# Later loads on the SyncE queue, and the SiLU gates computed on GpSimd instead of VectorE, in a hybrid decoder step

## The edit

The loads of a tile move in the order of SyncE's steps, from 83 and 73 units before the tile's iteration to 58 and 57 units before it. The two gates of a tile go from VectorE, where each was one instruction (add 1, multiply by z), to GpSimd, where each is two instructions. Their place among the other steps stays.

```diff
@@ mixers_order
         if f < NT:
-            add(b - 83, "sp", "load", f)
+            add(b - 58, "sp", "load", f)
             if f < EARLY:
-                add(b - 73, "sp", "load_b", f)
+                add(b - 57, "sp", "load_b", f)
             add(b + 4, "pool", "rope", f)
...
-            add(b + 22, "dve", "gates", f)
+            add(b + 22, "pool", "gates", f)
@@ VectorE
-            def gates(f):
-                dve.wait_ge(S["tanh_done"], nth("tanh", f))
-                dve.scalar_tensor_tensor(ga[:, f % 4, :], ga[:, f % 4, :], 1.0, prb[:, C_ZA - AW:C_ZA + 512 - AW],
-                                         ALU.add, ALU.mult)
-                dve.scalar_tensor_tensor(tgb[:, :], tgb[:, :], 1.0, prb[:, C_ZB - AW:C_ZB + 512 - AW],
-                                         ALU.add, ALU.mult).then_inc(S["gates_ready"], 1)
@@ GpSimd
+            def gates(f):
+                pool.wait_ge(S["tanh_done"], nth("tanh", f))
+                g = ga[:, f % 4, :]
+                pool.tensor_scalar(g, g, 1.0, None, ALU.add)
+                link(pool.tensor_scalar(tgb[:, :], tgb[:, :], 1.0, None, ALU.add))
+                pool.tensor_tensor(g, g, prb[:, C_ZA - AW:C_ZA + 512 - AW], ALU.mult)
+                pool.tensor_tensor(tgb[:, :], tgb[:, :], prb[:, C_ZB - AW:C_ZB + 512 - AW], ALU.mult)\
+                    .then_inc(S["gates_ready"], 1)
```

More of the change, by code:

```diff
@@ L930, in _ @@
                     ret_mask(*which)
-                elif name == "gates":
-                    gates(*which)
                 elif name == "ret_update":
@@ L1047, in _ @@
                     qdecay(*which)
+                elif name == "gates":
+                    gates(*which)
                 elif name == "gn_centre":
```

## What the kernel has to compute

```python
qa, ka, va, iq, ik, iw, za, qb, kb, vb, zb = ab_project(rmsnorm(yp, norm_w[layer]), pos_p, w_in_ab[j])
oa = dsa_prompt(qa, ka, va, iq, ik, iw, topk_p)
ob, r_new = retention_chunked(qb, kb, vb, zeros)
...
def ab_output(oa, za, ob, zb, gn_gain, w_out):
    obn = (obf - mu) * lax.rsqrt(var + EPS) * gn_gain
    ya = oa.reshape(Bn, T, A_WIDTH) * jax.nn.silu(za)
    yb = (obn.reshape(Bn, T, B_WIDTH) * jax.nn.silu(zb))
    return jnp.concatenate([ya, yb], axis=-1) @ w_out
```

## Where the time went without the edit

| what | value |
|---|---|
| median of 3 runs | 4388.43 us (4387.96 to 4399.16) |
| the profiled execution | 4387.96 us, span 4386.2 us |
| PE busy, whole span | 3493.9 us (80%) |
| DVE / ACT / POOL busy, whole span | 1881.2 / 1389.6 / 805.2 us |
| 500 to 600 us: PE / DVE / POOL busy | 39.76 / 38.44 / 55.17 us |
| 1000 to 1100 us: PE / DVE / POOL busy | 90.68 / 76.23 / 19.15 us |

### Profiler output for the unedited kernel

One profiled execution on the slowest core, in us unless ns is written; L12 is line 12 of the kernel. 1 busy time (PEld: TensorE's weight loads), 2 busy tenths in 40 slices (PEclk: granted clock), 3 DMA queues, 4 the chain that ended last, 5 costly groups with the idle time before them and its releaser, 6 DMA issues. The chain is left out here.

```text
span 4386.2 us, 48052 instructions
## 1 busy us (share of the span) xinstructions
PE 3493.9 (80%) x15465; PEld 2027.7 (46%) x15465; DVE 1881.2 (43%) x3884; ACT 1389.6 (32%) x2832; POOL 805.2 (18%) x1645
## 2 busy tenths in 40 slices
PE   8999458989998987823345988978979963987998
PEld 4445234555555555621222444434434443665665
DVE  0000066677777774221700150331421535674664
ACT  2111046566576756300101111111111113443442
POOL 0000342212121100000110000000000003775572
PEclk9999679999999977766677998989989986998999
DMA  4112235444333300022324011011010113222321
GB/s 177 51 66 83 91 95 174 152 137 123 121 118 99 96 18 3 7 63 63 81 80 158 34 45 56 24 53 48 26 60 33 39 33 108 97 91 88 126 78 58
DMA packets 261913, 345.60 MB, mean 79 GB/s; under 512 B 87237, under 2 KB 164078, under 8 KB 258830
## 3 DMA queue, kind: packets, MB, share of 16 engines
q1 hardware_dynamic: 231888, 319.94, 22.8%
q10 hardware_dynamic: 27776, 18.95, 1.3%
q0 software_dynamic: 2048, 4.20, 0.3%
HBM read 258.25 MB, written 85.06 MB: 78 GB/s over the span
## 5 line engine op out<-in xcount | busy, mean ns | idle before, releaser
L1877 PE MATMUL QB<-hT,w_c 128*128 128x512 f32 (+1 forms) x1280 | 480.0, 529 | 0.0
L283 PE MATMUL P0A<-w_all,hT 128*128 128x512 f32 (+1 forms) x1200 | 431.7, 521 | 0.0
L582 PE MATMUL PB<-wb,hT_ahead 128*128 128x512 f32 x704 | 366.0, 646 | 3.4 <-ACT prb L702 1.9
L606 PEld LDWEIGHTS PO<-vst,ptT 128*128 128x128 f32 x2176 | 295.4, 207 | 81.5 <-issue 43.6
L1877 PEld LDWEIGHTS QB<-hT,w_c 128*128 128x128 f32 x1280 | 220.3, 191 | 218.1 <-issue 218.1
L606 PE MATMUL PO<-vst,ptT 128*128 128x64 f32 x2176 | 308.7, 287 | 13.4 <-ACT ptT L722 13.2
L283 PEld LDWEIGHTS P0A<-w_all,hT 128*128 128x128 f32 x1200 | 207.5, 191 | 219.6 <-issue 219.6
L1843 PE MATMUL QS<-w_o,yT 128*128 128x512 f32 x544 | 275.8, 671 | 11.5 <-ACT yT L1975 11.5
L593 PE MATMUL PT<-ident,sm 128*128 128x128 f32 x1088 | 198.8, 308 | 106.0 <-ACT sm L714 105.8
L1866 PE MATMUL QA<-w_c,hT 128*128 128x512 f32 (+1 forms) x816 | 272.9, 491 | 9.3 <-ACT hT L1990 9.3
L2521 PE MATMUL RPJ<-w_co,oT 128*128 128x512 f32 x544 | 250.3, 610 | 4.2 <-ACT oT L2705 3.2
(11 more groups left out here) (405 smaller groups left out, 5200.0 us busy)
## 6 DMA issues: line engine op xcount, KB each, us to landing
wb<-in_w_in_ab SPq DMA_DIRECT2D x176, 512.0 KB, 3.6
out_c_all<-crow SPq DMA_DIRECT2D x272, 64.0 KB, 1.7
w_c<-in_w_in_c ACTq DMA_DIRECT2D x8, 1544.0 KB, 18.5
w_all<-in_w_in_ab SPq DMA_DIRECT2D x48, 256.0 KB, 6.4
out_pr_all<-pr_out SPq DMA_DIRECT2D x17, 546.0 KB, 2.7
pra<-out_pr_all SPq DMA_DIRECT2D x16, 546.0 KB, 4.5
x_rows<-in_x_all SPq DMA_DIRECT2D x17, 512.0 KB, 5.7
yab<-out_yab_all SPq DMA_DIRECT2D x17, 512.0 KB, 3.8
```

What stands on the lines that cost most here:

```text
L283: ins = pe.matmul(PA[u % 6][:, 0:b - a], hT[:, t % (LAG + 2), c, :], w_all[:, c, a:b], start=(c == 0), stop=(c == KD - 1))
L582: ins = pe.matmul(PB[:, :], hT[:, 2 * q + k, :], wb[:, u % 4, k, :], start=(q == 0 and k == 0), stop=(q == 3 and k == 1))
L606: ins = pe.matmul(PO[:, h * HD:(h + 1) * HD], ptT[:, v % 2, k * P:(k + 1) * P], vst[:, 4 * c + k, a * HD:(a + 1) * HD], start=(c == 0 and ...
L1877: ins = pe.matmul(PB[b % 2][:, 0:N], w_c[:, c, b * P:(b + 1) * P], hT[:, c, 0:N], start=(c == 0), stop=(c == KD - 1))
```

## Timing with the edit

Change in run time: +0.77%.

| | before | after |
|---|---|---|
| median | 4392.45 us (5 runs, 4387.96 to 4399.16) | 4424.41 us (5 runs, 4419.28 to 4435.65) |
| ratio | | 1.0077 (95% interval 1.006 to 1.0093) |
| span of the profiled execution | 4386.2 us | 4415.6 us |

The changed kernel is slower by 0.77%, 32 us by the medians. The forecast was a rise of 20 us to 4408 us, with a range of 4397 to 4418.

A forecast was written before the change was run, and what follows sets the result against it. The prediction took the first tiles of the layer-0 mixers to be bound by their chain through GpSimd, and TensorE to be about nine tenths busy later. It summed 21 + 2 - 3 = 20 us to 4408 us, range 4397 to 4418.

The forecast's parts named there:

- the load term: First tiles: loads queued behind the store of yb are exposed, an estimated 7 us on tiles 1, 2 and 3, 21 us.
- The gates at the start: First tiles: four GpSimd gates, about 5 us, fit the 4.42 us wait but for about 0.7 us; 2 us lost.
- The relief of VectorE: Later phase: DVE loses 1.4 us of work per tile, part given back; 3 us of gain over all tiles.
- the forecast's own row of 1.33 us: Later phase: a tiny DVE instruction took 1.33 us while a GpSimd product ran, so part of the relief is lost.
- The rival of the forecast: Later attention absorbs the late start while DVE's relief shortens its waits on every tile: about 4378 us; chance of faster 0.08.

## Review

### Why the prediction was right in kind and wrong in size

**The main cause.** The changed kernel is 32 us slower mainly because GpSimd waits 27 us for the loads of tiles 1, 2 and 3. The forecast named this cause: at its new place the load of the next tile stands in SyncE's order directly behind the store of yb, the gated output of the tile before; the store waits for that tile's last GpSimd product, and so the load of tiles 1, 2 and 3 is no longer hidden. This is shown. With the loads moved and the gates left on VectorE the kernel takes 4421.58 us against 4390.62 (ratio 1.0074), and GpSimd sits idle 27.5 us in three pieces ahead of the rotations. With both changes but the loads placed just ahead of the store instead of just behind it, the ratio is 1.0017, and the idle time is gone. The Trainium skill says where such a wait is taken: "DMA engines do not wait on semaphores — any semaphore wait happens on the issuing sequencer before dispatch" ("DMA: Bandwidth & Descriptors", section "Anatomy of one DMA — SWDGE (gpsimd) path"). The trace agrees: in the changed kernel the four loads of tile 1 are issued within 1.9 us of the store that held them, and not before.

**The step that failed: the size of the load term.** The forecast put the exposed load at 7 us per tile, 21 us for three: four issues of about 0.4 us (pra, two tables for the rotation, prb), and the landing of prb, the last of the four. Measured were 9.18, 8.53 and 9.34 us of idle GpSimd, 27.05 together. The issues were sized nearly rightly: 1.87 us from the store's issue to that of prb. The landing was not. It was taken from the row in which prb is issued 5 to 7 us behind pra, 4.9 us, with "some more" left inside a rounding; issued 1.4 us behind pra, with the two tables in between, it landed in 7.2 us. With only the load of prb moved behind the store, pra and the tables as before, it landed in 5.5 us, the wait was 6.1 us per tile, and the kernel took 4411.15 us. So the company of pra and the tables is worth about 1.7 us of landing per tile.

**A term that was missing.** The forecast's sum has none for TensorE's clock. With the loads alone moved the tiles from 3 on run 30.4 us late, 3 us more than the three waits. The rest is in tile 2: the same 58 matrix products took 12.27 us instead of 8.98, at a granted clock of 0.56 instead of 0.82. TensorE is on the chain there, and had stood still 8.9 us longer before. In this tile the clock was lower in all three kernels with the added wait, 0.56, 0.66 and 0.68, and 0.82 or 0.83 in the three without it. In tiles 1 and 3, where the pause was as much longer, the loads alone left it nearly as it was, 0.66 against 0.69 and 0.85 against 0.84. Why only tile 2 lost is not shown.

The clock also differed where no wait was added. From 484 to 490 us, ahead of the first matrix products of tile 0, it was 0.50 in all six kernels, the lower of TensorE's two levels (1.2 GHz). The stretch from 496 to 502 us, before and then in the changed kernel (the clock is the third number from the end):

```profile
496.00:502.00 6.00, 3.35 (x32) 2.80 (x32) 3.25 (x7) 1.78 (x4) 1.35 (x2) 1.00 0.61 170
```

```profile
496.00:502.00 6.00, 4.39 (x26) 3.70 (x26) 0.76 (x2) 1.63 (x3) 5.15 (x4) 0.50 0.01 1
```

There the clock was 0.76 and 0.78 in the two other kernels with the gates on GpSimd, and 1.00, the upper level (2.4 GHz), in both others with the gates on VectorE. The difference is there before the first gate ran, at 498 us: from 490 to 496 us the clock was 0.63 to 0.66 with the gates on VectorE and 0.50 to 0.52 with them on GpSimd. Why is not settled; each figure is of one execution. VectorE's sums of the retention output of tile 0, which GpSimd needs next, came 2.0 us later than before with the gates alone moved, and 3.1 us later in the changed kernel.

**The gates at the start.** The forecast let the four gate instructions of a tile, put at 5 us, overrun the 4.42 us in which GpSimd waits for VectorE's sums of the retention output, for 2 us over the first tiles. They took 1.52, 1.50, 1.27 and 1.27 us. With the gates alone moved, tile 4 starts its rotation 2.8 us late, near the forecast, but only in part by its mechanism. In tiles 1 and 2 GpSimd had no wait left, as forecast; in tiles 0 and 3 the gates fitted, and GpSimd still waited 0.45 and 0.70 us for the sums. In tile 0 these were late from TensorE, at the clock of 0.76 instead of 1.00. So some of the agreement in size is luck. Tile 5 is 6.5 us late; between the two TensorE ran at a granted clock of 0.60 instead of 0.87, and GpSimd had 2.28 us to spare behind the gates.

**The gain that did not come.** The relief of VectorE was put at 3 us. None was seen: with the gates alone moved the ratio is 1.0020 (1.0004 to 1.0036), and the median 2.4 us higher. TensorE's wait for the exponentials, which hang on VectorE's maxima, was 105.8 us before and 106.7 us after. Small VectorE instructions took back 6.8 of the 21.8 us, as the forecast's own row of 1.33 us had warned. That is not the whole of it, since VectorE was still busy 11.3 us less; why these 11.3 us shortened no wait is not shown. In the later phase the shift changes little: from 34.4 us at tile 5 to 32.8 at tile 15 in the changed kernel, from 30.5 to 30.4 with the loads alone.

**The rival of the forecast**, that later attention absorbs the late start, did not happen either. A shift that tile 5 has, tile 15 still has. The shift of 32.8 us at tile 15 is 27 us of exposed loads and some 5 to 6 us of slower tiles, the clock's part and the gates' part together; the forecast had 21, plus 2, minus 3. How much of the changed kernel's loss belongs to the gates can't be told more closely: the ratios with and without them, 1.0077 and 1.0074, lie within each other's intervals (1.006 to 1.0093 and 1.0057 to 1.0091).

### What to carry to other kernels

A load costs nothing for being late until it stands behind a wait that ends when its reader wants to start; so for each new place of a load, look at what precedes it in its queue and when that one's wait ends, ties included. When a load becomes exposed, take its landing time from a row with the same transfers in flight beside it, not from one where it travels alone. Read the granted clock of the stretch behind each new gap as well: here one of three tiles lost 2 to 3 us to it. Moving work off an engine is worth something only where a wait of the limiting engine gets shorter by it; here TensorE's wait for the exponentials stayed at 105.8 and 106.7 us.

### What was not expected of the hardware

The granted clock of TensorE in the first tiles moved the time by 2 to 4 us a tile in places where the change added no wait: it was 0.50, 0.76, 0.78 and 1.00 in the same stretch of tile 0, from 496 to 502 us, in kernels of this study. A small VectorE instruction of 0.22 us stretched to 0.59 and to 1.33 us beside a GpSimd product, while the longest VectorE instructions, the counts over 128x384 and more, took 236.5 us in all both before and with the gates moved.
